# The first mixer's queues of all five engines rewritten in a new order

### What is the reference?

```python
h = rmsnorm(x, ln1_g)
z = h @ w_in                                     # 1024 -> 256 | 512 | 256 | 256 | 4 | 4 | 1536
po = pool_mixer(z[..., :256], pool_w, pool_scale)            # means over 2, 4, 8, 16 tokens, 64x64 products
qk = silu(causal_dwconv(z[..., 256:768], m_conv))            # 4 taps
hm = mlstm_chunkwise(mq, mk, mv, mi, mf)                     # 4 heads, 2 chunks of 128 tokens
#    logf = log_sigmoid(f); g = cumsum(logf); running maximum of (i - g); decay = exp(...)
#    w = (q k^T) * decay; num = w v; hc = num / max(|den|, exp(-m))
hm = rmsnorm(hm, m_norm_g) * sigmoid(mo)
aq, ak = rmsnorm(q), rmsnorm(k)                              # 8 heads of 64
ao = softmax(causal(aq ak^T / 8)) av
x = x + concat(po, hm, ao) @ w_out
```

### What does the change do?

- At the start the second tile of x is loaded behind four halves of weights, not two; the warming products go from 20 and 8 to 16, 12 and a new 8 behind the turns of tile 1; both k-halves of the first unit of tile 0 stand ahead of tile 1's turns, and the splits and the evacuations of the turned tile are interleaved anew on ScalarE and VectorE.
- All small loads are issued from GpSimd (ScalarE issued nine). The input gates' weights and biases have a semaphore of their own, `gate_landed`, so that their product waits for three loads and stands ahead of the parameters' turns. The second block's gate weights are split later.
- The squares of q and k are taken by ScalarE out of PSUM (they were a product on GpSimd), and the last tap of the convolution is a scaled copy on ScalarE (VectorE did four taps).
- The gate scans stand ahead of the head scaling on VectorE; the spread of the running maxima stands two units later on TensorE; the turn of q and k stands later.
- The helpers of the attention are split into functions of one unit, and the queues call them one by one. The first scores stand ahead of the last units of v and of the output gate; the last units (18) are cut into k-halves with the turns of the attention weights between them. The buffer of turned weights has four slots, not three, in memory of `z_qk`, `conv_out` and `decay`; zeros are written into eight, three slots ahead of the scaling.
- The splits of the last two halves stand behind the whole mixer.

```diff
-KEEP = 8
+KEEP = 12
@@ the order on TensorE
-            pe_keep_clock(pe, 20)
+            pe_keep_clock(pe, 16)
...
-            pe_first_pair(pe, base, EV_A, 0)
-            pe_params(pe)
-            pe_bias_rows(pe)
-            pe_unit_tokens(pe, base + 4, EV_A, 2, 0)
-            pe.wait_ge(gate_lo_ready, 1)
...
-            pe_unit_tokens(pe, base + 4, EV_A, 3, 1)
-            turn_qk(0)
-            pe_unit_channels(pe, base + 8, EV_A, 4)
-            pe.wait_ge(mt_ready, 1)
-            turn_gates(u_g, 0).then_inc(ucols_turned, 1)
-            pe_unit_channels(pe, base + 9, EV_A, 5)
-            pe.wait_ge(ucols_read, 1)
...
-            pe_unit_channels(pe, base + 10, EV_A, 6)
-            pe_unit_channels(pe, base + 11, EV_A, 7)
-            turn_qk(1)
...
-                         {0: behind_first, 2: behind_second, 4: outputs_free, 10: turn_mixed})
+            for kh in range(2):
+                tokens(0, 0, kh, 0, True)
+            for half in range(2):
+                pe_turn(pe, 0, 1, half)
+            pe_keep_clock(pe, 8)
+            for kh in range(2):
+                tokens(0, 1, kh, 1, True)
+            tokens(4, 0, 0, 2)
+            gates()
+            pe_params(pe)
+            pe_bias_rows(pe)
+            tokens(4, 0, 1, 2)
+            for kh in range(2):
+                tokens(4, 1, kh, 3)
+            channels(8, 0, 1)
+            pe.wait_ge(mt_ready, 1)
+            turn_gates(u_g, 0).then_inc(ucols_turned, 1)
+            channels(9, 1, 2)
+            channels(10, 2, 3)
+            channels(11, 3, 4)
+            turn_qk(0)
+            channels(12, 2, 7)
+            spread_maxima()
+            channels(13, 3, 8)
...
+            turn_qk(1)
...
+            scores(0)
+            chunk_scores()
+            scores(2)
+            pe.wait_ge(evac_done, EV_A + 11)
+            tokens(18, 0, 0, 2)
+            numerators()
+            tokens(18, 0, 1, 2)
+            scores(4)
+            tokens(18, 1, 0, 4)
+            pe.wait_ge(evac_done, EV_A + 13)
+            turn(0)
+            tokens(18, 1, 1, 4)
+            turn(2)
+            scores(6)
+            pe.wait_ge(probT_zeros, 8)
+            pe.wait_ge(hc_ready, 1)
+            pe.wait_ge(evac_done, EV_A + 14)
+            values(0)
+            turn(4)
+            pooled()
+            values(2)
+            turn(6)
+            turn_mixed()
+            values(4)
+            values(6)
@@ ScalarE
-                act.activation(z_qk[:, a, 512 * m:512 * m + 512], ps[:, 2 * m + a, :], ACT.Copy).then_inc(evac_done, 1)
+                act.activation(z_qk[:, a, 512 * m:512 * m + 512], ps[:, 2 * m + a, :], ACT.Copy)
...
+                act.activation(qk_squares[:, a, :], ps[:, 2 * m + a, :], ACT.Square).then_inc(evac_done, 1)
...
+                act.activation(conv_in[:, c, 3:3 + T], src, ACT.Copy)
+                act.activation(conv_out[:, c, :], src, ACT.Copy,
+                               scale=par[:, MCONV + 12 + c:MCONV + 13 + c]).then_inc(evac_done, 1)
@@ VectorE
+            splits(6, 4)
+            input_gates()
+            head_sums(0)
+            running_maxima()
+            splits(10, 1)
+            head_scale(0)
+            splits(11, 3)
+            head_sums(1)
...
+            splits(15, 2)
+            taps(0)
+            decays()
+            splits(17, 1)
+            head_scale(1)
...
+            dve_mix(dve, 4, bank2(7), 6)
+            splits(26, 2)
@@ GpSimd
-                z = z_qk[:, :, 512 * m:512 * m + 512]
-                pool.tensor_tensor(qk_squares, z, z, ALU.mult).then_inc(qk_sq, 1)
...
+            pool.wait_ge(mqk_done, M_HEADS)
+            zeros_of((0, 1, 2))
+            scales(0)
+            scales(2)
...
+            zeros_of((3,))
+            scales(4)
+            scales(6)
@@ loads
-                                    if h == 2:
+                                    if h == 4:
                                         load_x(1)
...
+            for g, row, src in row_sources:
+                pool.dma_start(rows[row:row + src.shape[0], g, :], src).then_inc(rows_landed, 16)
+            for n, name in ((AQ, "a_q_g"), (AK, "a_k_g")):
+                for twice in range(2):
+                    pool.dma_start(rows[n:n + 1, 0, twice * DH:(twice + 1) * DH], io[name]).then_inc(rows_landed, 16)
+            pool_rstd(pool, 0, 1)
+            for dst, src in ((gate_w, w_in[:, 1280:1288].rearrange("(k p) n -> p k n", p=P)),
+                             (gate_bias[:, 0:1], io["m_b_i"].rearrange("a h -> h a")),
+                             (gate_bias[:, 1:2], io["m_b_f"].rearrange("a h -> h a"))):
+                pool.dma_start(dst, src).then_inc(gate_landed, 16)
```

More of the change, by code:

```diff
@@ L295, in build_program @@
         w1_k, w1_v = (bias[:, 8 * z:8 * z + 8, :].rearrange("p h (m e) -> p (h m) e", e=P) for z in range(2))
-        probT_a = [[spare(x, (4 + 2 * n) * T, 4 * P) for n in range(2)] +
-                   [nc.alloc_sbuf_tensor_at(f"probT_a{m}", [P, 4 * P], F32R, offset=arena_at + 4 * (decay_at + 512 * m))]
-                   for m, x in enumerate((ahi, alo))]
+        probT_a = [[nc.alloc_sbuf_tensor_at(f"probT_a{m}{n}", [P, 4 * P], F32R, offset=arena_at + 4 * (first + 512 * m))
+                    for n, first in enumerate((z_qk_at, z_qk_at + 1024, conv_at, decay_at))] for m in range(2)]
         probT_n = [spare(x, 2 * T, 4, 3 * P) for x in (ahi, alo)]
@@ L1262, in act_start @@
             act_square_sum(act, 0)
+            act_turned(act, 0, 0, 0)
             for h in range(2):
                 act_split(act, h)
-            for h in range(2):
-                act_turned(act, 0, 0, h)
-            act_square_sum(act, 1)
+            act_turned(act, 0, 0, 1)
             for h in range(2, 4):
                 act_split(act, h)
+            act_square_sum(act, 1)
+            act_split(act, 4)
             for h in range(2):
@@ L1272, in act_start @@
             act.dma_start(consts[:, N_FIRST:], io["shape_constants"][:, N_FIRST:]).then_inc(const_landed, 16)
-            for h in range(4, HALF_SLOTS):
-                act_split(act, h)
+            act_split(act, 5)
         def act_params(act):
@@ L1300, in dve_start @@
             dve_apply(dve, 0, 0)
+            dve_turned(dve, 0, 0, 0)
             for h in range(2):
                 dve_split(dve, h)
-            for h in range(2):
-                dve_turned(dve, 0, 0, h)
-            spread_sum(1)
+            dve_turned(dve, 0, 0, 1)
             for h in range(2, 4):
                 dve_split(dve, h)
+            spread_sum(1)
             dve_apply(dve, 0, 1)
@@ L1331, in turned_weights @@
                 return [x[:, u % 4, :] for x in probT_n]
-            return [x[u % 3][:, P:4 * P] for x in probT_a]
-        def pe_attention(pe, u0, n, q, k, turn_order, values, buf, between={}):
[L1338 to L1362, removed]
@@ new lines, in turned_weights, with pe_scores @@
+            return [x[u % 4][:, P:4 * P] for x in probT_a]
+        def pe_scores(pe, u0, i, q, k):
+            u = u0 + i
+            if u >= 2:
+                pe.wait_ge(max_ready, u)
+            for t in range(NT):
+                for step in range(3):
+                    for x in range(2):
+                        (q_h, q_l), (k_h, k_l) = q(i + x, t), k(i + x)
+                        w, m = ((q_h, k_h), (q_h, k_l), (q_l, k_h))[step]
+                        last = pe.matmul(ps[:, x, t * T:(t + 1) * T], w, m, start=step == 0, stop=step == 2,
+                                         skip_group_check=True)
+                        if t == NT - 1 and step == 2:
+                            last.then_inc(scores_done, 1)
@@ new lines, in pe_turn_weights @@
+        def pe_turn_weights(pe, u0, i, turn_order, buf):
+            u = u0 + i
+            pe.wait_ge(scaled_ready, u + 1)
+            if u >= 2:
+                pe.wait_ge(probT_ready, u - 1)
+            for m, block in enumerate(turn_order):
+                last = pe.transpose(ps[:, 2 + u % 2, m * P:(m + 1) * P], buf[0][:, u % PROB_SLOTS, block * P:(block + 1) * P],
+                                    ident)
+            last.then_inc(probT_done, 1)
+        def pe_attention(pe, u0, n, q, k, turn_order, values, buf, between={}):
@@ L1370, in pe_attention @@
                 if 2 <= j < n // 2 + 2:
-                    turn(2 * j - 4)
-                    turn(2 * j - 3)
+                    pe_turn_weights(pe, u0, 2 * j - 4, turn_order, buf)
+                    pe_turn_weights(pe, u0, 2 * j - 3, turn_order, buf)
                 if j >= 3:
                     values(2 * j - 6)
-        def dve_attention(dve, u0, n, add, buf, between={}):
[L1378 to L1402, removed]
@@ new lines, in dve_maximum @@
+        def dve_maximum(dve, u0, i, add, buf):
+            u = u0 + i
+            s, nmax = buf[0][:, u % PROB_SLOTS, :], buf[1]
+            dve.wait_ge(scores_done, u + 1)
+            if u >= 4:
+                dve.wait_ge(exp_done, u - 3)
```

(213 more changed lines are left out.)

397 lines of the change are left out of this document (164 added, 233 removed).

### What did one profiled run look like?

How to read it: one execution, slowest core, us unless ns; L and a number is a source line. 1 busy time by engine, 2 the same in 40 slices (tenths; PEclk the granted TensorE clock), 3 DMA queues, 4 the chain that set the end, 5 groups by cost and what they waited for, 6 DMA issues and landing times.

```text
span 1420.1 us, 21176 instructions
## 1 busy us (share of the span) xinstructions
PE 1378.7 (97%) x7575; PEld 1173.5 (83%) x7577; DVE 888.7 (63%) x1284; ACT 677.2 (48%) x1026; POOL 128.9 (9%) x227
## 2 busy tenths in 40 slices
PE   8898999999999999999999999999999999999997
PEld 5787899998888878988888887888879998788885
DVE  4776677676555456487755557554466987755455
ACT  5464455544444445476544443544446754444441
POOL 4512100000000001074100000000000001000000
PEclk9899999999999999999999999999999999999999
DMA  9433765663655556523555554755545524565550
GB/s 302 126 113 104 233 212 179 189 189 122 209 190 193 192 163 179 192 46 105 197 188 179 190 192 140 234 194 189 189 149 178 178 85 131 171 206 179 194 188 30
DMA packets 190045, 242.18 MB, mean 171 GB/s; under 512 B 7664, under 2 KB 171910, under 8 KB 189990
## 3 DMA queue, kind: packets, MB, share of 16 engines
q1 hardware_dynamic: 184448, 226.59, 49.8%
q0 software_dynamic: 5152, 13.72, 3.3%
q10 hardware_dynamic: 390, 1.13, 0.2%
HBM read 238.76 MB, written 1.07 MB: 169 GB/s over the span
## 4 chain that ended last, share of the span: by engine, by line
PE 88%; DVE 6%; ACT 2%; issue 1%; DMA 1%; POOL 1%; SPq 0%; DVEq 0%; ACTq 0%; POOLq 0%
PE ps L716 21%; PE ps L718 21%; PE ps L717 21%; PE ps L564 6%; PE ps L565 6%; PE ps L566 6%; DVE wlo L543 2%; PE ps L2480 1%; PE ps L833 1%; PE ps L1349 1%; PE ps L1360 1%; DMA raw<-w_in 1%; PE ps L692 1%; ACT whi L533 1%; PE ps L2078 1%
## 5 line engine op out<-in xcount | busy, mean ns | idle before, releaser
L559 DVE TENSOR_TENSOR wlo<-raw,whi 128x1024 fp32r<-128x1024 f32 x270 | 323.4, 1223 | 129.7 <-ACT whi L551 129.7
L716 PE MATMUL ps<-whi,ahi 128*128 128x512 f32 x920 | 364.6, 396 | 10.4 <-DVE alo L706 7.9
L718 PE MATMUL ps<-wlo,ahi 128*128 128x512 f32 x920 | 359.3, 391 | 0.0
L717 PE MATMUL ps<-whi,alo 128*128 128x512 f32 x920 | 358.5, 390 | 0.0
L551 ACT ACTIVATE whi<-raw 128x1024 fp32r<-128x1024 f32 x270 | 277.2, 1055 | 127.1 <-PE ps L718 103.3
L716 PEld LDWEIGHTS ps<-whi,ahi 128*128 128x128 f32 x920 | 172.8, 188 | 48.0 <-DVE alo L706 8.3
L718 PEld LDWEIGHTS ps<-wlo,ahi 128*128 128x128 f32 x920 | 172.7, 188 | 36.9
L717 PEld LDWEIGHTS ps<-whi,alo 128*128 128x128 f32 x920 | 173.0, 188 | 34.2
L543 DVE TENSOR_TENSOR wlo<-raw,whi 128x1024 fp32r<-128x1024 f32 x142 | 170.0, 1234 | 45.2 <-ACT whi L533 44.8
L564 PE MATMUL ps<-ahi,whi 128*128 128x256 f32 x656 | 188.4, 287 | 0.2 <-ACT arena L2552 0.2
L565 PE MATMUL ps<-alo,whi 128*128 128x256 f32 x656 | 187.3, 285 | 0.0
(11 more groups left out here) (408 smaller groups left out, 1573.3 us busy)
## 6 DMA issues: line engine op xcount, KB each, us to landing
raw<-ffn_w_gate SPq DMA_DIRECT2D x88, 512.0 KB, 3.9
raw<-ffn_w_up SPq DMA_DIRECT2D x88, 512.0 KB, 4.8
raw<-ffn_w_down SPq DMA_DIRECT2D x88, 512.0 KB, 4.1
raw<-w_up SPq DMA_DIRECT2D x44, 512.0 KB, 3.8
raw<-w_down SPq DMA_DIRECT2D x22, 512.0 KB, 4.0
raw<-w_in SPq DMA_DIRECT2D x16, 512.0 KB, 6.0
raw<-nsa_w_in SPq DMA_DIRECT2D x8, 1024.0 KB, 5.7
raw<-hgrn_w_in SPq DMA_DIRECT2D x16, 512.0 KB, 4.9
```

What stands on the lines that cost most here:

```text
L559: dve.tensor_tensor(lo, raw_half(h), hi.bitcast(F32), ALU.subtract).then_inc(lo_ready, 1)
L716: pe.matmul(dst, a_h, w_h, start=first, stop=False, skip_group_check=True)
L717: pe.matmul(dst, a_l, w_h, start=False, stop=False, skip_group_check=True)
L718: return pe.matmul(dst, a_h, w_l, start=False, stop=last, skip_group_check=True)
```

### How fast was the old version?

| | |
|---|---|
| median of 3 runs | 1423.37 us |
| lowest to highest | 1420.11 to 1423.41 us |
| profiled execution, its own time | 1421.87 us |
| its span in the profile | 1420.1 us |
| TensorE (PE) busy | 1378.7 us, 97% |
| weight loads (PEld) busy | 1173.5 us, 83% |
| VectorE (DVE) busy | 888.7 us, 63% |
| ScalarE (ACT) busy | 677.2 us, 48% |
| GpSimd (POOL) busy | 128.9 us, 9% |
| chain that ended last | PE 88%, DVE 6%, ACT 2%, issue 1%, DMA 1%, POOL 1% |

### Did it help?

New time over old: 0.9877, so faster.

| | before | after |
|---|---|---|
| median | 1422.52 us (4 runs) | 1404.68 us (4 runs, 1403.68 to 1405.73) |
| ratio, 95% interval | | 0.9877 (0.9860 to 0.9894) |
| profiled execution, its own time and its span | 1421.87 and 1420.1 us | 1405.73 and 1403.9 us |
| PE busy | 1378.7 us | 1375.4 us |
| chain that ended last | PE 88% | PE 92% |

The kernel is faster by 17.8 us, or 1.2%.

A forecast was written before the change was run, and what follows sets the result against it. TensorE was taken to bound the kernel; 8 us of waits, 0.5 us at the start and 3.5 us of clock sum to 12 us, less 2 us for new waits: a gain of 10 us, 1413 us, range 1406 to 1420.

The forecast's parts named there:

- What bounds the kernel, and what the change aims at: TensorE bounds the kernel where the change acts; only its idle time and the slower clock behind it can be won.
- the idle time won: TensorE's waits behind the start: 8 us of 10.3 us taken as gone, with 2 us given back for new waits.
- the 10.3 us of waits behind the start: TensorE's waits: 4.3 us for gate scans, 1.9 us for decays, 4.1 us for scaled attention weights; 8 us taken as gone.
- new waits: TensorE waiting anew on VectorE, which has little slack with the same work in less time: 2 us given back.
- the wait of 4.1 us: TensorE's wait for the scaled attention weights, one of the three waits of which 8 us together were to go.
- the waits of 4.3 and 1.9 us: TensorE's waits for the gate scans (4.3 us) and the decays ahead of the second turn of q and k (1.9 us).
- The clock: Stretches with and behind the waits, at 0.88, 0.91 and 0.94, lose 6.7 us of full speed; 3.5 us taken as won.
- The start: Later x tile gives about 1 us of the 2.5 us wait for weights; 8 new warming products leave 0.5 us.
- The danger named for GpSimd's ten more loads: Loads delay second tile's power and gate weights by 5 to 6 us; with other losses, about 1429 us; slower at 0.06.

### Why was the prediction right in kind and wrong in size?

**What bounds the kernel, and what the change aims at: right.** The forecast was that nothing is won but idle time of TensorE and the slow clock behind it. The two traces show it: 643 and 644 products behind the start, idle time down from 12.1 to 1.1 us, and 4.2 us less for the products at a clock of 0.98 where it was 0.94. With 1.7 us at the start that is the 17.0 us by which the mixer and its projection are shorter; the kernel's median fell by 17.8 us, from 1422.52 to 1404.68.

**The step that failed is the idle time won: the prediction took 8 us of the 10.3 us of waits behind the start as gone and gave back 2 us for new waits, since VectorE has little slack.** The net was 6 us; it measured 11.0. All of the 10.3 us went and no new wait came behind the start; a wait of 0.8 us that the sum left out went too, and one of 0.5 us stayed. For the 2.3 us held back the prediction gave no reason. The 2 us for new waits were drawn from VectorE's busy time (21.76 of 28, 14.58 of 19 and 19.49 of 27 us), and a busy share doesn't say whether the piece that TensorE wants stands early or late in the queue. After the change VectorE is busy for 15 to 17 of each 20 us, and TensorE waits for next to none of it (0.5 us). The scans, and in the attention the maxima and reciprocals, now stand ahead of splits that nobody needs yet. This step is 5.0 of the 7 us that the forecast missed of the 17.0; the start is 1.2 of them and the clock 0.7.

**The main cause is the order in which VectorE and ScalarE take up their work, shown once by undoing a part and once by doing a part alone.** With only the old order of head norm, gates and scans put back on VectorE the changed kernel took 1411.8 us, 7.1 us more: one wait of 5.0 us and a clock of 0.83 behind 40 us. With only the splits of the last two halves moved behind the attention the old kernel took 1417.0 us, 4.9 us less: the wait of 4.1 us fell to 0.7 (with its neighbour, 4.9 to 2.2) and the clock there rose from 0.91 to 1.00. The two, taken one from each kernel, come to about 12 of the 17.8 us; they need not add up exactly, as each was measured with another order around it. The rest lies in the other moves (the decays and the spread of the maxima, the place of the first scores, the fourth slot, the start's interleaving), which weren't tried one by one.

**The Trainium skill, TensorE: Matmul & The Clock Gate, section "Architectural detail: the array is 16× 32×32, not 1× 128×128", says that ScalarE and VectorE take their queues strictly first in, first out.** The runs agree: five calls on one engine put in another order, with no work added, cost 7.1 us.

**The waits don't add up, and the prediction treated them as if they did.** The chain of waits before the change has no piece of TensorE from 29.2 to 67.8 us: it runs through VectorE, ScalarE and GpSimd (start, us, what):

```profile
28.91 0.24 PE ps L718
29.18 0.60 ACT arena L1683
...
35.38 3.87 POOL arena L1947
...
45.29 2.36 DVE wlo L543 x2
...
67.39 0.27 DVE arena L1865
67.80 1.27 PE ps L1553 x8
```

With only the scans moved ahead of two splits in the old kernel the waits of 4.3 and 1.9 us vanished, a new one of 3.8 us came up at TensorE's next need of VectorE, and the gain was 1.8 us in the median (3.1 us in the profiled execution). In the changed kernel all of the 10.3 us came off. There the whole chain has another order, and the spread of the maxima stands behind three more units of TensorE (10, 11 and 12), not two as the list of the change has it. By this trace VectorE's copy for it is done at 49.3 us and the spread starts at 57.8. In its old place behind unit 9, which ends at about 48.1 us, it would have waited for about 1 us. That is an estimate from these times; no run moved the spread alone. The forecast met neither side of this: it had the waits as separate prices, each with some chance to go.

**The clock: right in kind, a little low.** The forecast was 3.5 us of 6.7; 4.2 us came. Most of the slow time hung on the waits: with products of zeros in the three waits of the old kernel the clock rose from 0.83 to 0.97 and from 0.91 to 0.95 in the first two stretches and to 1.00 in the third. The kernel won nothing by it (1423.8 us), and in its trace the products held the second turn of q and k for 2.8 us. One fall, behind the spread of the maxima, has no wait near it in the changed kernel and stayed.

**The start: 0.5 us forecast, 1.7 measured.** The part that the forecast priced, the later load of x and the new products, was right: with both undone the changed kernel took 1405.1 us, 0.5 us more, which is within the spread of the runs. What it left out is the new order of TensorE's first units, the interleaving of splits and evacuations and the small loads, 1.2 us or so together.

**The danger named for GpSimd's ten more loads didn't come.** The second tile's power waited for its input, not for the loads: GpSimd was idle for 3.6 us ahead of it, and the last of the gates' weights and biases came 0.9 us late for ScalarE, which cost TensorE nothing. The change of engine for the squares made no difference in the new order either: with them back on GpSimd the kernel took 1404.7 us, the same.

### What carries over to other kernels?

When in-order queues feed one bounding engine, look at each wait for what stands ahead of the wanted piece in the releaser's queue, and ahead of its releaser's in turn; the engine that the profile names may be only the last link. Price the waits of one chain together: here mending one moved the wait to the next need, and mending all returned the idle time and most of the slow clock behind it. The busy share of the feeding engine isn't a reason to discount, as long as its work on TensorE's behalf can stand ahead of work that runs far in advance.

### What did the runs show of the hardware?

The granted clock also falls without a wait. In the changed kernel TensorE was busy for 20.00 of each 20 us from 40 to 80 us, and the clock was 0.91 in the second of the two stretches, at the lower level from about 60.8 to 64.1 us. That is just behind the spread of the maxima, whose products use 4 of the 128 rows:

```profile
57.82 1.99 PE L1571 MATMUL ps<-ffn_buf,consts 4*128 4x256 f32 x8
...
62.36 0.41 PE L563 MATMUL ps<-ahi,whi 128*128 128x256 f32 x1
```

The weight product took 0.41 us there and 0.28 us at the full clock; 0.41 us is what it takes at the lower of the two levels, 1.2 GHz. The fall isn't tied to one place in time. With the old order of head norm, gates and scans put back the spread starts at 64.13 us, and the clock falls at about 67.8 us, again with TensorE busy all through. Yet with the old loads and warming products put back the same queue from 60 to 80 us had a clock of 1.00:

```profile
60.00:80.00 20.00, 20.00 (x129) 17.22 (x130) 16.54 (x35) 14.50 (x19) 2.88 (x8) 1.00 0.29 90
```

So a fall behind such a piece is possible, not certain; that the piece is its cause is a guess, as no run took it away. The four executions of the changed kernel lie in two pairs, 1403.68 and 1404.00 against 1405.37 and 1405.73 us, 1.7 us apart, about what the fall from 60 to 80 us costs (0.09 of 20 us). The mean clock of the whole execution was 0.998 in the faster pair and 0.997 in the slower one, and the four executions with the squares back on GpSimd, and the four with the old loads, split in the same way; that the pairs are due to this one fall is likely and wasn't tested. The Trainium skill, TensorE: Matmul & The Clock Gate, section "What's actually happening", says that the gate's monitor runs freely and doesn't start anew with the kernel. The runs agree as far as they go: one stretch of instructions met both levels.
